# Thirteen blocks of a Conformer-like trunk transposed by DMA instead of TensorE

**Trace summary.** How to read it: one execution, slowest core, us unless ns; L and a number is a source line. 1 busy time by engine, 2 the same in 40 slices (tenths; PEclk the granted TensorE clock), 3 DMA queues, 4 the chain that set the end, 5 groups by cost and what they waited for, 6 DMA issues and landing times.

```text
span 1193.4 us, 18883 instructions; the slowest of 8 cores (1188.5 to 1193.4 us)
## 1 busy us (share of the span) xinstructions
PE 1169.7 (98%) x6460; PEld 616.2 (52%) x6460; DVE 638.6 (54%) x790; ACT 402.6 (34%) x688; POOL 98.8 (8%) x178
## 2 busy tenths in 40 slices
PE   5999999999999999999999999999999999999997
PEld 4444444444466666444665444444444666666443
DVE  3233222222299899877377788899566422222232
ACT  5268511224412211243554412211356511111111
POOL 1100000010011110000100111111000100000000
PEclk8999999999999999999999999999999999999999
DMA  8999943369766664323994999966438994444221
GB/s 203 184 217 198 203 86 78 106 136 191 140 99 107 101 107 73 87 100 102 193 159 140 219 157 138 129 112 98 130 95 265 225 179 74 72 71 72 86 80 61
DMA packets 44762, 157.31 MB, mean 132 GB/s; under 512 B 5792, under 2 KB 6944, under 8 KB 44640
## 3 DMA queue, kind: packets, MB, share of 16 engines
q0 software_dynamic: 25136, 90.68, 47.9%
q1 hardware_dynamic: 13200, 43.55, 12.3%
q10 hardware_dynamic: 6336, 21.87, 4.7%
HBM read 211.60 MB, written 36.37 MB: 208 GB/s over the span
## 4 chain that ended last, share of the span: by engine, by line
PE 94%; DMA 2%; ACT 2%; issue 1%; DVE 1%; SPq 0%; ACTq 0%; DVEq 0%; POOLq 0%
PE psg L497 30%; PE psu L502 30%; PE psd L535 26%; PE psd L579 4%; PE psd L556 2%; DMA sb_stg<-xp 2%; PE pst L591 2%; DMA sb_w<-wgu 1%; PE psd L599 0%; ACT sb_xn L736 0%; PE psg L610 0%; PE psu L611 0%; ACT sb_xa L812 0%; DVE sb_stg L975 0%; DVE sb_xb L1086 0%
## 5 line engine op out<-in xcount | busy, mean ns | idle before, releaser
L535 PE MATMUL psd<-sb_w,sb_h 128*128 128x512 bf16 (+1 forms) x1496 | 326.1, 379 | 0.0
L951 DVE TENSOR_TENSOR sb_h<-psu,sb_sg 128x368 bf16<-128x368 f32 (+1 forms) x220 | 131.9, 600 | 268.0 <-PE psu L502 251.8
L701 ACT ACTIVATE sb_sg<-psg 128x368 f32<-128x368 f32 (+1 forms) x220 | 115.8, 526 | 412.2 <-PE psg L497 411.9
L535 PEld LDWEIGHTS psd<-sb_w,sb_h 128*128 128x128 bf16 (+1 forms) x1496 | 147.6, 99 | 171.7
L497 PE MATMUL psg<-sb_xb,sb_w 128*128 128x368 bf16 x1200 | 211.5, 319 | 0.3 <-ACT sb_sg L710 0.3
L502 PE MATMUL psu<-sb_xb,sb_w 128*128 128x368 bf16 x1200 | 211.5, 319 | 0.0
L497 PE MATMUL psg<-sb_xa,sb_w 128*128 128x512 bf16 x800 | 190.7, 381 | 4.8 <-ACT sb_xa L765 3.1
L502 PE MATMUL psu<-sb_xa,sb_w 128*128 128x512 bf16 x800 | 189.5, 380 | 0.0
L736 ACT ACTIVATE sb_xn<-sb_stg 128x1024 bf16<-128x1024 f32 (+1 forms) x67 | 70.8, 1056 | 251.1 <-DVE sb_stg L975 241.9
L497 PEld LDWEIGHTS psg<-sb_xb,sb_w 128*128 128x128 bf16 x1200 | 117.1, 98 | 70.3 <-issue 0.7
L502 PEld LDWEIGHTS psu<-sb_xb,sb_w 128*128 128x128 bf16 x1200 | 117.4, 98 | 69.6
(11 more groups left out here) (110 smaller groups left out, 572.2 us busy)
## 6 DMA issues: line engine op xcount, KB each, us to landing
sb_w<-wgu POOLq DMA_DIRECT2D x88, 512.0 KB, 16.8
sb_w<-wd POOLq DMA_DIRECT2D x44, 512.0 KB, 5.5
xr<-sb_stg ACTq DMA_DIRECT2D x32, 512.0 KB, 3.7
sb_stg<-xr SPq DMA_DIRECT2D x32, 512.0 KB, 4.9
sb_stg<-xp SPq DMA_DIRECT2D x30, 512.0 KB, 10.6
xr<-bout POOLq DMA_DIRECT2D x16, 512.0 KB, 9.8
sb_w<-win POOLq DMA_DIRECT2D x12, 512.0 KB, 17.6
yp<-sb_stg SPq DMA_DIRECT2D x8, 512.0 KB, 2.6
```

Of the source, the lines that this page charges most:

```text
L535: ins = e.matmul(psd[DNO[x] % 2][0:rows, :], lhsT=h[:, j, c0:c0 + rows], rhs=flat_w(n0, flat), start=(j == 0), stop=(j == JC - 1))
L701: e.activation(out=dst[:, 0:N], in_=psg[UNIT_NO[u] % 2][:, 0:N], func=AF.Silu).then_inc(a_g.s, 1)
L951: e.tensor_tensor(out=h[:, j, c0:c0 + N], in0=psu[UNIT_NO[u] % 2][:, 0:N], in1=sg_t[k][:, 0:N], op=ALU.mult).then_inc(v_un.s, 1)
```

**Old kernel.**

| | before |
|---|---|
| median time | 1192.24 us |
| profiled execution, its time | 1195.29 us |
| its span on the slowest core | 1193.4 us |
| TensorE matmul busy | 1169.7 us, 98% |
| VectorE busy | 638.6 us, 54% |
| ScalarE busy | 402.6 us, 34% |
| share of TensorE in the chain that ended last | 94% |
| transposes (line 591) matmul busy | 30.3 us, x392 in the page's group |

**Task.**

```python
def hybrid_layer(x, ...):
    x = x + 0.5 * swiglu(rmsnorm(x, g1), w1g, w1u, w1d)      # f = 0
    h = rmsnorm(x, gm)
    z = h @ w_in + b_in
    u = z[..., :C_CONV] * jax.nn.sigmoid(z[..., C_CONV:2 * C_CONV])
    ...
    x = x + jnp.concatenate([c, q], axis=-1) @ w_out + b_out # c: conv + LayerNorm + swish, q: pooling
    x = x + 0.5 * swiglu(rmsnorm(x, g2), w2g, w2u, w2d)      # f = 1
    return x, ...
# y = rmsnorm(x, norm_final); d_model 1024, d_ff 2816, 2064 prompt + 64 sample tokens per core
```

**Patch.** The first down phase's blocks (`d1`), but the last two of each group, are left out of TensorE's and ScalarE's list. Once a block's normalised rows are written, SyncE issues eight DMA transposes from `sb_xn` to `sb_xa` or `sb_xb`, ahead of the load that reuses that block's staging buffer. The projection and the reuse of `sb_xn` wait for the DMA's semaphores.

```diff
+BY_DMA = [("d1", b) for G in range(2) for b in BLOCKS[G][:-2]]
+BY_PE = [v for v in NORMED if v not in BY_DMA]
+TNO = {v: n for n, v in enumerate(BY_PE)}
...
-        a_t = sig("a_t", NORMED)
+        a_t = sig("a_t", BY_PE)
+        d_t = [sig(f"d_t{i}", [(v, k) for n, v in enumerate(BY_DMA) if n % NXN == i for k in range(KC)], 16) for i in range(NXN)]
...
+        def transposed(v):
+
+            if v in TNO:
+                return pe_t.s, pe_t.at(v)
+            x = d_t[BY_DMA.index(v) % NXN]
+            return x.s, x.at((v, KC - 1))
...
-                    e.wait_ge(a_t.s, a_t.at((k, blocks_in(G, t)[-1])))
+                    for b in blocks_in(G, t):
+                        if (k, b) in BY_DMA:
+                            e.wait_ge(*transposed((k, b)))
+                    if (k, blocks_in(G, t)[-1]) in TNO:
+                        e.wait_ge(a_t.s, a_t.at((k, blocks_in(G, t)[-1])))
...
-                    if f == 0 and len(done) >= 2 and b < BLOCKS[G][-1]:
-                        transpose(("d1", done[-2]))
...
-                    e.wait_ge(pe_t.s, pe_t.at(NORMED[XNO[v] - NXN]))
+                    e.wait_ge(*transposed(NORMED[XNO[v] - NXN]))
...
-                    if f == 0 and 1 <= i < len(BLOCKS[G]) - 1:
-                        evacuate(("d1", b - 1))
...
                     was = VISITS[n - NSTG]
+                    if was in XNO:
+                        e.wait_ge(v_xn.s, v_xn.at(was))
+                    if was in BY_DMA:
+                        b = was[1]
+                        G = group_of(b)
+                        for kc in range(KC):
+                            e.dma_start_transpose(out=xT[G][:, kc, local(b):local(b) + 128], in_=xn_t[XNO[was] % NXN][:, kc * 128:(kc + 1) * 128]
+                                                  ).then_inc(d_t[BY_DMA.index(was) % NXN].s, 16)
                     if was[0] != "n1":
                         e.wait_ge(*stored(was))
-                    if was in XNO:
-                        e.wait_ge(v_xn.s, v_xn.at(was))
```

More of the change, by code:

```diff
@@ L312, in pst_of @@
         def pst_of(v):
-            n = XNO[v]
+            n = TNO[v]
             if n in (2, 3):
@@ L378, in build_program @@
                     + [("wd", 1, 1, k) for k in range(DSL - 1)])
-        pe_t = sig("pe_t", NORMED)
+        pe_t = sig("pe_t", BY_PE)
         ln_steps = [(G, t, c) for G in range(2) for t in range(len(TILES[G])) for c in range(4)]
@@ L587, in transpose @@
                 e.wait_ge(v_xn.s, v_xn.at(v))
-                if n >= 4:
-                    e.wait_ge(a_t.s, a_t.at(NORMED[n - 4 if n < 6 else n - 2]))
+                m = TNO[v]
+                if m >= 4:
+                    e.wait_ge(a_t.s, a_t.at(BY_PE[m - 4 if m < 6 else m - 2]))
                 for kc in range(KC):
```

**Estimate beforehand.** The prediction took TensorE to bound the kernel where the change acts: 13 x 0.45 = 5.85 us of transposes removed from 1192.2 us, with the added DMA transposes hidden, gave 1186.5 us, range 1184.5 to 1212.

**After the run.** Change in run time: +4.0%.

The changed kernel takes 1241.33 us (median of 4 runs, 1237.72 to 1242.1) against 1192.22 us before: ratio 1.0402, 95% interval [1.0389, 1.0416], 4% slower.

The account below looks back on a forecast made before the run.

Parts of the forecast that it names:

- What the change removes: Eight transposes between two blocks' matmuls on TensorE, 0.45 us a block, for 13 blocks: 5.85 us saved.
- a constant price held against a deadline: First group's 48 DMA transposes were given 74 us before the projection's tile, 1.5 us each even if strictly serial.
- the phases' mean shares of 0.42 and 0.38: DMA engines' busy shares in the two first down phases, read as leaving room for the added transposes.
- the deadline at 278 us: Start of the projection's tile needing the transposed blocks, 278.23 us, some 2.7 us earlier with six blocks' transposes gone.
- Overlap with room to spare: On SyncE's queue, back-to-back transposes should overlap most of the 1.6 us an ordinary 32 KB transfer took to land.
- The three buffers: Buffers for normalised rows, claimed to add no earlier limit at 1.5 us a transpose.
- The slower case: Transposes one by one at about 2 us make TensorE wait in both groups: about 1234 us; slower by over 0.2%: chance 0.28.

**Why the prediction was wrong.**

The main cause of the 49 us: the last blocks' DMA transposes were in flight together with the eleven weight loads that start as each down phase ends, and took about 30 us to land instead of 2.7; TensorE stood 45.2 us in four waits and lost 9.7 us more at a lower clock behind them (granted 0.50 from 276 to 282 us, at the end of the first wait). With those weight loads cut to a sixteenth and nothing else changed, the kernel took 1191.49 us, not 1241.33.

**What the change removes was sized right.** The forecast took 13 x 0.45 = 5.85 us off TensorE. With a block's transposes in one DMA instruction, so that nothing waits, the kernel took 1186.98 us, 6.1 us below the kernel before.

**The step that failed: a constant price held against a deadline.** The forecast gave 48 transposes 74 us of room, 1.5 us each if strictly serial, and took the DMA engines to be free from the phases' mean shares of 0.42 and 0.38. The quiet price was within that: SyncE took 1.2 us for each, and an estimate from the quiet rows (start of the sixth block 256.31, some 10.3 us for its eight, 2.7 us to land) has the last one there at some 269 us, about 2 us ahead of its tile, which without waits would have started at some 271 us (11.8 us after the phase's end, as with one instruction a block). Two readings in the room were slightly off and did not decide it: the first block's rows were ready at 203.05 us, not 201.3, and the tile of blocks one to four starts at 274.61 us, not 278.23.

But the mean hid the end of the phase. The kernel before already shows it there: GpSimd's first weight load, then windows (us, busy time of TensorE, its weight loads, VectorE, ScalarE and GpSimd, granted clock, DMA share, GB/s):

```profile
253.12 0.53 POOL L1268 DMA_DIRECT2D sb_w<-wgu  x1 [64.30 <-PE psd L535]
...
246.00:262.00 16.00, 16.00 (x88) 7.75 (x87) 4.21 (x6) 2.36 (x4) 2.64 (x5) 1.00 0.62 124
262.00:266.00 4.00, 4.00 (x20) 1.79 (x19) 1.46 (x3) 2.36 (x4) 2.11 (x4) 1.00 1.02 156
...
262.00:280.00 18.00, 18.00 (x110) 9.93 (x109) 5.91 (x10) 9.74 (x15) 3.70 (x7) 1.00 1.03 198
```

Weight slots that the last block's matmuls free start GpSimd's loads, and the DMA share stands above 1 from 262 to 280 us, over the deadline at 278 us that the forecast had set. The room ended where the weights began, not at the deadline. In the changed kernel the chain of the last block's instructions on SyncE reads (start us, us):

```profile
256.31 1.42 SPq L1336
...
259.13 4.23 SPq L1336
...
272.94 7.72 SPq L1336
...
280.70 16.74 DMA sb_xa<-sb_xn
```

The first two instructions take 1.42 and 1.31 us; the next five, issued while the weight loads are in flight, take 2.82 to 7.72 us, and the last transpose needs 16.74 us more to land.

**Overlap with room to spare was assumed of the issue, too.** The forecast let back-to-back transposes overlap most of the 1.6 us that a small store took. Landing overlapped, issue did not: eight instructions and a row load held SyncE 11.5 us a block against 9.5 us of matmuls, so the sixth block started 11 us after its rows were there (256.31 for 243.78 + 1.28), inside the weight loads. The slow issue brought the transposes into the loads, and the overlap cost the time. At the same pace but with the last four blocks of a group left to TensorE it took 1189.11 us; with one instruction a block, but the last one held back into the weight loads, 1218.0 us, that transpose landing after 34.2 us.

**The three buffers did add a limit.** The forecast said that they would not at 1.5 us a transpose. Once the weight loads held back the fifth block's transposes as well, they did: ScalarE waited 20.80 us for the fifth block's buffer, and TensorE's first wait of 17.0 us hung on it, ahead of the tile that needs the data.

**The slower case was named, and its time nearly hit by luck.** It assumed 2 us for each transpose throughout and gave 1234 us. No such price was there: most transposes cost 1.2 us, and the last block of the first group cost 27.6 us for eight. Row loads in the same queue, a rival for the cause, were not it: cut to a sixteenth, the kernel still took 1240.0 us.

The Trainium skill ("VectorE: DVE Perf Modes", the three transpose paths) gives 1309 ns for a 128x128 block by DMA. The trace's 1.2 us of issue is near it and its 2.7 us to landing is not. The 1.2 us belongs to the instruction and not to the block: eight such pieces in one instruction took 1.22 us of issue as well and 3.1 us to land.

The Trainium skill ("DMA: Bandwidth & Descriptors", queues, rings and completion order) says that a DMA engine goes round its queues packet by packet. By that rule a transfer made of many small packets pays for each one with a large packet of every other busy queue. With the weight loads' same bytes in packets a quarter as large, landing fell from up to 36.5 us to at most 11.5 us and the kernel from 1241.33 to 1202.46 us; this agrees with the rule and does not show the turns.

**What to carry to other kernels.**

Take the room for a transfer from the windows around its deadline, not from the phase's mean DMA share, and look for what the end of the phase itself sets off; here freed weight slots started eleven loads. A DMA transpose cost its queue the same 1.2 us for 128x1024 as for 128x128, so give one instruction as large a tile as the buffers allow, and let it land before bulk loads begin: that made the same change 6.1 us faster instead of 49 us slower. Where it can't land in time, leave those blocks on TensorE: 0.45 us a block was cheaper than any of the waits here.

**What had not been expected of the hardware.**

- A DMA transpose of 128x1024 bf16 took SyncE 1.22 us, as one of 128x128 did (median 1.20 us between 200 and 245 us, 1.08 to 2.02), and landed in 3.1 us, where one of 128x128 took 2.7.
- The changed kernel moved 61401 packets for 44762 before: (61401 - 44762) / 104 = 160 packets for a 32 KB transpose. In one instruction a block it was (58488 - 44762) / 13 = 1056 for 256 KB, 132 for each 32 KB.
- Away from other traffic, separate transposes used little of the DMA engines (a share of 0.15 from 226 to 230 us) but held the issuing queue 10 to 12 us for eight; next to weight loads of 512 KB the same 32 KB took over ten times as long to land (30.3 us for 2.7).
- In the 17 us wait the granted clock went from 1.00 (2.4 GHz) to 0.50 (1.2 GHz) by the stretch from 270 to 276 us, with TensorE idle from 265 us on, and a group of eight 368-column matmuls right after took 2.41 us instead of 1.25.
